# Visiting 32 experts in pairs of 256+64 or 192+128 rows, with 64-row parts as float32 column tiles, in place of blocks of 128 rows

**Profile.** One profiled execution on the slowest core, in us unless ns is written; L12 is line 12 of the kernel. 1 busy time (PEld: TensorE's weight loads), 2 busy tenths in 40 slices (PEclk: granted clock), 3 DMA queues, 4 the chain that ended last, 5 costly groups with the idle time before them and its releaser, 6 DMA issues.

```text
span 2702.5 us, 37407 instructions
## 1 busy us (share of the span) xinstructions
PE 2603.0 (96%) x12420; PEld 1936.0 (72%) x12420; DVE 2155.0 (80%) x2119; ACT 1589.9 (59%) x1635; POOL 621.6 (23%) x489
## 2 busy tenths in 40 slices
PE   6999998999989699999999999999999999999998
PEld 3765564555557578888778887888888888888885
DVE  1114356676757699999999999999999999999997
ACT  2212234444542277777777777777777777777774
POOL 0000041655662112222121112212112222111112
PEclk9999998999989799999999999999999999999999
DMA  7530031000113745542965999596669766859994
GB/s 273 210 110 1 25 89 69 5 7 3 34 44 117 251 138 197 195 146 69 358 208 189 381 382 375 189 348 239 204 202 365 254 217 217 279 196 388 383 382 153
DMA packets 229550, 533.19 MB, mean 197 GB/s; under 512 B 26897, under 2 KB 30386, under 8 KB 228370
## 3 DMA queue, kind: packets, MB, share of 16 engines
q1 hardware_dynamic: 212976, 482.23, 49.1%
q0 software_dynamic: 13680, 49.81, 7.8%
q10 hardware_dynamic: 2834, 0.36, 0.1%
HBM read 493.97 MB, written 38.37 MB: 197 GB/s over the span
## 4 chain that ended last, share of the span: by engine, by line
PE 60%; DMA 3%; issue 1%; DVE 1%; ACT 0%; POOL 0%; POOLq 0%; DVEq 0%; ACTq 0%
PE PS L1998 54%; PE PS L1991 3%; DMA acc_dram<-y,idxs 2%; PE PS L2010 1%; DMA xg<-h_dram,idxg 1%; PE PS L2079 1%; DVE wl L2199 0%; PE PS L2087 0%; DVE y L2251 0%; PE PS L2090 0%; DVE xTl L2192 0%; DVE hid L2222 0%; DVE hTl L2192 0%; ACT wh L2117 0%; DVE outs L2285 0%
## 5 line engine op out<-in xcount | busy, mean ns | idle before, releaser
L2199 DVE TENSOR_TENSOR wl<-w,wh 128x2048 fp32r<-128x2048 f32 x576 | 1289.9, 2286 | 9.8 <-ACT wh L2117 3.8
L2117 ACT ACTIVATE wh<-w 128x2048 fp32r<-128x2048 f32 x576 | 1103.7, 1917 | 299.2 <-PE PS L1998 289.6
L1998 PE MATMUL PS<-wh,xTh 128*128 128x512 f32 x1536 | 498.4, 406 | 2.0 <-DVE xTl L2192 2.0
L1998 PE MATMUL PS<-wl,xTh 128*128 128x512 f32 x1536 | 475.7, 391 | 0.0
L1998 PE MATMUL PS<-wh,xTl 128*128 128x512 f32 x1536 | 474.1, 390 | 0.0
L1966 POOL DMA_INDIRECT acc_dram<-y,idxs x47 | 172.6, 3672 | 984.8 <-DVE y L2251 961.2
L1998 PEld LDWEIGHTS PS<-wl,xTh 128*128 128x128 f32 x1536 | 288.8, 188 | 62.5
L1998 PEld LDWEIGHTS PS<-wh,xTl 128*128 128x128 f32 x1536 | 288.7, 188 | 62.3
L1998 PEld LDWEIGHTS PS<-wh,xTh 128*128 128x128 f32 x1536 | 285.9, 189 | 66.0 <-DVE wl L2199 2.9
L1998 PE MATMUL PS<-wh,hTh 128*128 128x512 f32 x768 | 251.6, 409 | 0.0
L1998 PE MATMUL PS<-wh,hTl 128*128 128x512 f32 x768 | 240.3, 394 | 0.0
(11 more groups left out here) (373 smaller groups left out, 3106.3 us busy)
## 6 DMA issues: line engine op xcount, KB each, us to landing
w<-in_w_gu_dram SPq DMA_DIRECT2D x512, 512.0 KB, 8.6
w<-in_w_down_dram SPq DMA_DIRECT2D x128, 1024.0 KB, 10.9
later_wmod<-in_w_mod_dram SPq DMA_DIRECT2D x8, 2048.0 KB, 8.0
wmod<-in_w_mod_dram SPq DMA_DIRECT2D x8, 1024.0 KB, 14.5
x<-in_x_dram SPq DMA_DIRECT2D x8, 512.0 KB, 3.6
rowm<-rowm_dram SPq DMA_DIRECT2D x16, 256.0 KB, 3.3
w_out<-in_w_out_dram SPq DMA_DIRECT2D x1, 4096.0 KB, 13.1
ox<-in_x_dram SPq DMA_DIRECT2D x8, 512.0 KB, 4.1
```

The lines of the kernel that those rows point to most:

```text
L1998: mm = pe.matmul(PS[:, bank + g, :], op[:, k, :], ws[slot][:, kk, g, :], start=(bank == DN and k == 0 and op is xs[0] and ws is whv), stop ...
L2117: act.activation(wh[c % SLOTS][:, :], w[c][:, :], ACT.Copy).then_inc(s_hi, 1)
L2199: dve.tensor_tensor(wl[c % SLOTS][:, :], w[c % NW][:, :], wh[c % SLOTS][:, :].bitcast(F32), ALU.subtract).then_inc(s_lo, 1)
```

**Old kernel.**

- median of 3 runs: 2703.12 us
- span of the profiled execution, first to last instruction: 2702.5 us
- PE busy: 2603.0 us, 96%
- DVE busy: 2155.0 us, 80%
- ACT busy: 1589.9 us, 59%
- POOL busy: 621.6 us, 23%
- moved by DMA: 533.19 MB, mean 197 GB/s

**Computes.**

```python
def routed_ffn(h, router_w, router_b, w_gu, b_gu, w_down, b_down):
    logits = (t @ router_w + router_b).astype(jnp.float32)
    top_logit, top_idx = lax.top_k(logits, TOP_K)          # TOP_K = 4 of N_EXPERTS = 32
    gates = jax.nn.softmax(top_logit, axis=-1)
    ...
    def expert_block(args):
        xb, e = args                                       # rows of one expert, D = 1024 wide
        gu = xb @ w_gu[e] + b_gu[e]                        # (1024, 2048)
        glu = jnp.minimum(gu[:, :D_FF], SWIGLU_LIMIT)
        lin = jnp.clip(gu[:, D_FF:], -SWIGLU_LIMIT, SWIGLU_LIMIT)
        return (glu * jax.nn.sigmoid(SWIGLU_ALPHA * glu) * (lin + 1)) @ w_down[e] + b_down[e]   # (1024, 1024)
```

**Modification.** The experts are ordered by their row counts (expert 0 is put last). Place by place the larger ones are paired with the smaller ones: 16 pairs, each of a big and a small visit. In 10 pairs the big visit has room for 192 rows (a part of 128 and a part of 64) and the small one for 128. In 6 pairs, those with the largest experts, the big visit has room for 256 rows (two parts of 128) and the small one for 64. Rows over the capacity go to extra blocks of 128 after the pairs, of which there are always at least two. For the counts above only the expert with 471 rows is over its 256, by 215 rows, which is two extra blocks. So there are 34 visits with 34 parts of 128 rows (10 + 10 + 12 + 2) and 16 parts of 64 rows (10 + 6).

All parts of a visit use a chunk while it is split once. A part of 128 rows is computed as before. A part of 64 rows is not split: it multiplies the float32 chunk as it was loaded, with 64 stationary columns, and the two halves of the 512 output columns go to partitions 0 to 63 and 64 to 127 of one PSUM bank (`gate_up` and `down`, with `part.half`). A visit with a 64-row part alone (`narrow`) has no splits at all. To make room, the rings have 3 slots instead of 4. GpSimd gathers one or two parts per visit before the additions of the visit that has just ended, and adds one or two parts. The loads of a chunk wait for its split where a visit only splits, and for its use where a visit has a 64-row part.

`phase_route` computes the places, capacities and extra blocks, and its tables are 82 blocks wide instead of 64. `phase_output` writes 2 more blocks of 128 zero rows into each of two DRAM arrays' padding, where there was one. The core of the diff, with indentation cut:

```diff
@@ constants and plan of visits
-NBLK = 64
+NV, NPAIR, NBIG = 2 * NE // 2, NE // 2, 6
+N192 = NPAIR - NBIG
+C_SPILL, NS = 3 * NPAIR, 34
+NBLK = C_SPILL + NS
+def visit_plan():
+    cap, col, visit = np.zeros(NE), np.zeros(NE), np.zeros(NE)
+    for r in range(NE):
+        small = NPAIR - 1 <= r < NE - 1
+        top = (r if r < NPAIR - 1 else NE - 2 - r) if r < NE - 1 else None
+        if r in (NPAIR - 1, NE - 1):
+            pair = 0
+        elif top < NBIG:
+            pair = top + N192
+        else:
+            pair = top - NBIG + 1
+        wide = pair >= N192
+        cap[r] = (64 if wide else 128) if small else (256 if wide else 192)
+        col[r], visit[r] = 3 * pair + 2 * small, 2 * pair + small
+    return cap, col, visit
@@ phase_output, SyncE: two more blocks of zeros, for padding rows
-    sp.dma_start(acc[TX], junk[:, :]).then_inc(s_pad, 16)
-    sp.dma_start(h2d[TX], junk[:, :]).then_inc(s_pad, 16)
+    for t in range(TX, TX + 2):
+        sp.dma_start(acc[t], junk[:, :]).then_inc(s_pad, 16)
+        sp.dma_start(h2d[t], junk[:, :]).then_inc(s_pad, 16)
@@ phase_route, VectorE: the place of every expert by its row count
+    chain.done(dve.scalar_tensor_tensor(out=key[:, :], in0=tot[:, :, TX - 1], scalar=float(NE), in1=grid[:, G_KEY:G_KEY + NE],
+                                        op0=ALU.mult, op1=ALU.add))
+    chain.done(dve.memset(key[:, 0:1], -1.0))
+    chain.done(dve.tensor_tensor(above[:, :, :], bc(key[:, :].unsqueeze(1), [P, NE, NE]), bc(key[:, :].unsqueeze(2), [P, NE, NE]), ALU.is_gt))
+    chain.done(dve.tensor_reduce(place[:, :], above[:, :, :], AX.X, ALU.add))
...
+    chain.done(dve.tensor_copy(capcol.rearrange("p a e -> p (a e)"), PS[:, 6, 0:2 * NE]))
+    cap, first_lane = capcol[:, 0, :], capcol[:, 1, :]
+    chain.done(dve.tensor_tensor(nb[:, :], tot[:, :, TX - 1], cap, ALU.subtract))
+    chain.done(dve.tensor_scalar(nbi[:, :], nb[:, :], 0.0, float(P - 1), ALU.max, ALU.add))
...
@@ phase_route, GpSimd: the first gathers
-    pool.indirect_dma_start(out=m.xg[:, :], out_offset=None, in_=a["h2"],
+    for p in range(2):
+        pool.indirect_dma_start(out=m.xg[p][:, :], out_offset=None, in_=a["h2"],
...
@@ phase_experts: parts of a visit (number, half, banks); slots
-SLOTS = 4
+SLOTS = 3
+WIDE = (Part(0, False, (0, 1), (4, 5), (0, 1), 0, 6), Part(1, False, (2, 3), (6, 7), (2, 3), 1, 7))
+MIXED = (Part(0, False, (0, 1), (4, 5), (0, 1), 0, 6), Part(1, True, (2,), (6,), (2,), 1, 7))
+FULL = (Part(0, False, (6, 7), (0, 1), (4, 5), 6, 7),)
+NARROW = (Part(0, True, (6,), (0,), (4,), 6, 7),)
+SPILL = (Part(0, False, (0, 1), (2, 3), (4, 5), 6, 7),)
+FOR_BIG, FOR_SMALL, FOR_SPILL = ((0, 1), (2, 3)), ((4,), (5,)), ((6,), (7,))
+N_SPLIT = 2 * N192 + NBIG
@@ SyncE: loads
+    with sp.Fori(0, N192) as i:
+        e = expert(sp, 2 * i + 1)
+        for c in range(NW):
+            sp.wait_ge(s_used, 2 * i * NW + (c + 1))
+            m.load_weights(sp, e, c, s_w[c])
+        e = expert(sp, 2 * i + 2)
+        for c in range(NW):
+            sp.wait_ge(s_lo, (2 * i + 1) * NW + (c + 1))
+            m.load_weights(sp, e, c, s_w[c])
...
@@ TensorE
+    def gate_up(part, c, kk):
+        b, k, s = part.second if c >= 4 else part.first, 2 * (c % 4) + kk, c % SLOTS
+        end = c % 4 == 3 and kk == 1
+        if part.half:
+            for u in range(2):
+                mm = pe.matmul(PS[64 * u:64 * u + 64, b[0], :], xTr[part.n][:, k, :], wrv[c][:, kk, :, Q * u:Q * u + Q], start=False, stop=end)
+            return mm
+        for x, ws in ((xTh, whv), (xTh, wlv), (xTl, whv)):
+            for g in range(2):
+                mm = pe.matmul(PS[:, b[g], :], x[part.n][:, k, :], ws[s][:, kk, g, :], start=False, stop=end and x is xTl)
+        return mm
+    def visit(v, split, parts, following, rows_in, y_before=4):
+        raw = split is None
+        pe.wait_ge(s_sel, v + 1)
+        pe.wait_ge(s_el, 4 * v + 1)
+        bias(parts[0], 0)
+        for c in range(NW):
+            if raw:
+                pe.wait_ge(s_w[c], landed(v, c))
+            else:
+                pe.wait_ge(s_lo, split * NW + (c + 1))
+            if c == y_before:
+                pe.wait_ge(s_y, v + 1)
+            if c == 2 and len(parts) == 1:
+                pe.wait_ge(s_el, 4 * v + 2)
+            if c == 4:
+                for part in parts:
+                    mm = bias(part, 1)
+                mm.then_inc(s_bias, 1)
+            if c == 8:
+                pe.wait_ge(s_el, 4 * v + 3)
+            if c == 10:
+                pe.wait_ge(s_el, 4 * v + 4)
+            for part in (parts if c % 2 == 0 else parts[::-1]):
+                if c == 0 and part.n == 1:
+                    pe.wait_ge(s_el, 4 * v + 2)
+                    bias(part, 0)
+                for kk in range(2):
+                    mm = down(part, c, kk) if c >= 8 else gate_up(part, c, kk)
+            mm.then_inc(s_used, 1)
+            if c == (6 if raw else 5):
+                pe.wait_ge(s_h, 2 * v + 1)
+                turn_hidden(parts, 0)
+            if c == (9 if raw else 8):
+                pe.wait_ge(s_h, 2 * v + 2)
+                turn_hidden(parts, 1)
+            if c == 9 and following:
+                pe.wait_ge(s_xg, rows_in)
+                turn_rows(following, 0)
+            if c == 10 and following:
+                turn_rows(following, 1)
+    with pe.Fori(0, N192) as i:
+        visit(2 * i, 2 * i, MIXED, FOR_SMALL, 48 * i + 16)
+        visit(2 * i + 1, 2 * i + 1, FULL, FOR_BIG, 48 * i + 48)
+    with pe.Fori(N192, NPAIR) as i:
+        visit(2 * i, i + N192, WIDE, FOR_SMALL, 48 * i + 16)
+        visit(2 * i + 1, None, NARROW, FOR_BIG, 48 * i + 48)
...
@@ ScalarE: a split waits for its slot
+        def this(c):
+            split(c, v, v * NW + (c - SLOTS + 1))
...
@@ VectorE: a narrow visit
+        hidden(NARROW, 0, v, before)
+        columns(NARROW, v, col)
+        selector(v)
+        keep_hidden(0, NARROW[0].lower)
+        hidden(NARROW, 1, v, before)
+        split(0, n_split * NW + 1)
+        keep_hidden(1, NARROW[0].upper)
+        turn_kept(xT, 0, WIDE, FOR_BIG[0], n_eh)
+        split(1, n_split * NW + 2)
+        turn_kept(xT, 1, WIDE, FOR_BIG[1], n_eh + 2)
+        result(NARROW, v)
+        split(2, n_split * NW + 3)
```

More of the change, by code:

```diff
@@ L1 @@
+from collections import namedtuple
 from contextlib import contextmanager
@@ L1997, in product, with bias @@
+                def bias(part, j):
+                    b = part.second if j else part.first
+                    if part.half:
+                        both = m.bias3.rearrange("r (g n) -> r g n", g=2)
+                        for u in range(2):
+                            mm = pe.matmul(PS[64 * u:64 * u + 64, b[0], :], sel[:, 0:64], both[:, :, H * j + Q * u:H * j + Q * u + Q], start=True, stop=False)
+                    else:
                         for g in range(2):
-                            mm = pe.matmul(PS[:, bank + g, :], op[:, k, :], ws[slot][:, kk, g, :],
-                                           start=(bank == DN and k == 0 and op is xs[0] and ws is whv),
-                                           stop=(last and op is xs[1]))
@@ new lines, in down @@
+                def down(part, c, kk):
+                    b, k, s = part.down, 2 * (c - 8) + kk, c % SLOTS
+                    begin, end = k == 0, k == KD - 1
+                    if part.half:
+                        for u in range(2):
+                            mm = pe.matmul(PS[64 * u:64 * u + 64, b[0], :], hTr[part.n][:, k, :], wrv[c][:, kk, u, :], start=begin, stop=end)
+                        return mm
+                    for x, ws in ((hTh, whv), (hTh, wlv), (hTl, whv)):
+                        for g in range(2):
+                            mm = pe.matmul(PS[:, b[g], :], x[part.n][:, k, :], ws[s][:, kk, g, :],
+                                           start=begin and x is hTh and ws is whv, stop=end and x is hTl)
+                    return mm
@@ new lines, in _, with silus, visit, ahead @@
+                rows_kept(1, MIXED, FOR_BIG[1], 2)
+                split(1, 0, None)
+                split(2, 0, None)
+                def silus(parts, j, before):
+                    for p, part in enumerate(parts):
+                        n = Q if part.half else H
+                        act.wait_ge(s_g, before + (len(parts) * j + p + 1))
+                        act.activation(hid[p][:, 0:n], hid[p][:, 0:n], ACT.Silu).then_inc(s_sg, 1)
+                def visit(v, parts, before, following, banks, next_split):
+                    def this(c):
+                        split(c, v, v * NW + (c - SLOTS + 1))
+                    def ahead(c):
+                        if next_split:
+                            split(c, v + 1, v * NW + (NW + c - SLOTS + 1))
+                    this(3)
@@ new lines, in narrow @@
+                def narrow(v, before):
+                    silus(NARROW, 0, before)
+                    silus(NARROW, 1, before)
+                    split(0, v + 1, None)
```

(36 more changed lines are left out.)

519 lines of the change are left out of this document (290 added, 229 removed).

**Predicted.** TensorE was taken to bound the visits, with VectorE only 1.5 us behind. A stage of 1641.2 us against 1716.4 (-75.2) and +9 for routing gave -66 from the 2702.5 span: 2637 us, range 2606 to 2684.

**Outcome.** Change in run time: -2.5%.

The changed kernel takes 2642.4 us (median of 4 runs, 2641.1 to 2643.6) beside 2704.1 us for the kernel before on the same chip (4 runs): a ratio of 0.9754, 95% interval 0.9722 to 0.9787. It is 62 us faster; the forecast was 2637.0 in a range of 2606 to 2684. Run again beside the last experiments, on another chip, it took 2642.9 us (5 runs) beside 2697.0 us for the kernel before (9 runs): a ratio of 0.9799, interval 0.9785 to 0.9812, so 54 us there.

A forecast was written before the change was run, and what follows sets the result against it.

The forecast's parts named there:

- The 0.6: Whole kernel: the median of the runs was put 0.6 us above the profiled span, 2636.5 becoming 2637.
- Parts of 128 rows, 35.65 us: Expert stage: each such part keeps its matmuls, biases and transposes, so 34 x 35.65 = 1212.1 us.
- the pair of tiles, 0.86 us: 64-row parts: two column tiles run side by side, 0.86 us for each of 24 k-steps, 20.6 us.
- Edges, 0.175 us: Each change between full-width float32r and column-tiled float32 work costs 0.175 us, about 0.35 a group.
- The stalls, 2 us a visit, 24 in all: Visits with a single 128-row part: TensorE waits for splits on three slots, in 10 small visits and 2 extra blocks.
- it overdraws the room by 1.0 us, twice a visit: VectorE's hidden step of 2.03 us exceeds the 1.0 us of room that three slots leave a split.
- the upper bound of the stalls: Rival, chance 0.11: ScalarE's Silu and copies add to the split waits, 5 us a visit, 2673 us in all.
- Narrow visits: The 6 visits with a 64-row part alone: 24.0 us each, 144 us together.
- Sum of the stage: Expert stage: 1212.1 + 258 + 144 + 0.9 + 24 + 2.2 = 1641.2 us, against 1716.4 before.
- slow start, idle turns, the two extra visits: Stage: 2.2 us for slow first matmuls, 0.9 for turning a missing part, extra blocks at 35.65 plus 2 of waits.
- Routing, +9: Before the stage: new VectorE rows and a second gather delay the first matmul to 961.2, bounds +4 and +14.
- Weights behind narrow visits, GpSimd: nothing: Stage: transfers and GpSimd cost nothing; rival, chance 0.04: late weights, up to 10 us at 6 places, 2697 us.

The follow-up runs named there:

- narrow-order: Changed kernel with VectorE making the second hidden tile ahead of split 0 in narrow visits: 2637.9 us.
- eight-group: Changed kernel with eight groups of the largest kind (256+64 rows) in place of six: 2634.3 us.
- the two runs on the tiles: Changed kernel with both column halves of 64-row parts in one column tile, 2963.3 us; separately, with the second half left out, 2645.0 us.
- three-slot kernel: Kernel before with three slots for split weights instead of four, steps put where slots come free: 2899.1 us beside 2699.8.
- split 6 first: Changed kernel with ScalarE doing split 6 ahead of the first Silus in visits of one part: 2629.0 us.
- second-stall run: Changed kernel; in one-full-part visits split 9 precedes VectorE's second hidden step, split 10 the second Silu, the tile turns after chunk 9: 2652.2 us.
- four edits: Changed kernel with eight large groups, split 6 ahead of the Silus, hidden tile ahead of split 0, second bias beside its part's matmuls: 2615.5 us.
- all edits together: Changed kernel with the four edits and also the reordering of the second-stall run: 2612.2 us.

**Why the prediction was right.**

The predicted 2637.0 us was 5.4 under the median. By the profiled execution: the stage is 3.0 us longer than forecast, the first matmul 0.6 earlier, the tail 1.6 longer (35.6 against 34.0; I had costed it at nothing), and the median lies 2.2 us above the span, not 0.6. That is 5.6, with 0.2 of rounding. The tail's 1.6 us is clock, not work: in its first 11.5 us the kernel before ran at a granted clock of 1.00, the changed one at 0.85, and the narrow-order and eight-group kernels, whose tails ran at 1.00 there, took 34.1 us. The 0.6 was a wrong term: it set the span of one execution against the median of others, and every execution on record takes 1.8 us or more beyond its own span. And the gain by itself, 66 us in the forecast, was 62 on one chip and 54 on the other; what sets the kernel before 7 us apart between the two is not known.

```profile
2668.50:2680.00 11.50, 11.50 (x33) 5.44 (x32) 7.53 (x8) 5.41 (x12) 2.50 (x9) 1.00 0.00 0
```

```profile
2604.60:2616.00 11.40, 11.40 (x28) 5.77 (x28) 6.23 (x7) 4.26 (x10) 1.73 (x9) 0.85 0.00 0
```

- **Parts of 128 rows, 35.65 us, and the pair of tiles, 0.86 us.** Right. Both came from the earlier trace rows, and the two runs on the tiles show 0.856 and that half the work takes the same time. The shape standing in another phase of the same kernel was worth more than any argument.
- **Edges, 0.175 us.** Right: 0.33 to 0.37 a group, against 0.35.
- **The stalls, 2 us a visit, 24 in all.** The size was right (23.8 us of waits), the mechanism half of it. The step "it overdraws the room by 1.0 us, twice a visit" treats both hidden steps as VectorE's. For the second it holds. The first went through ScalarE's queue, where the Silu stands ahead of a split; I had that only as the upper bound of the stalls. The room was wrong too: I left out the biases and transposes (6.35 us, not 5.46) and added the hidden step to ScalarE's half of the split, beside which it can run. That 0.8 and 1.2 make the 2.0 of 1.0 and 1.0 is in part luck. With the restart the two cost about 1.0 and 1.4 us, so 29 rather than 24.
- **Narrow visits.** I gave the hidden tile of a 64-row visit no wait. It stood behind split 0 on VectorE, 0.8 us in each of 6, 4.6 in all, and the narrow-order run got it back. Such an order could have been read from the code: what is queued ahead of the instruction that TensorE waits for next. The narrow visit's own work was about 0.4 us less than taken, so the pair comes to 95.66 against 95.3.
- **Sum of the stage.** 10 x 0.27 us in mixed and full, 6 x 0.36 in wide and narrow make +4.9; the stage is only 3.0 longer, so about 2 us of other terms (slow start, idle turns, the two extra visits) were taken too high. I did not take them apart.
- **Routing, +9.** The first matmul came 8.4 us later, by errors that cancel: the phases before ended 3.0 us sooner in this execution, which is luck, and from the scan to the first matmul it took 11.4 us more, not 9. The rows that answer to the earlier trace rows:

```profile
916.00 0.69 DVE L1838 TENSOR_TENSOR_SCAN tot<-resets,PS 128x256 f32<-128x256 f32 x1 [1.06 <-PE PS L1799]
...
917.14 2.21 DVE L1844 TENSOR_TENSOR above<-key 128x1024 f32<-128x1024 f32 x1
...
925.94 1.22 DVE L1868 TENSOR_TENSOR ohc<-oh,rank 128x1024 f32<-128x1024 f32 x1
...
946.77 1.18 POOL L1779 DMA_INDIRECT xg<-h_dram,tokens  x1 [4.89 <-DVE tokens L1903]
948.26 0.95 POOL L1779 DMA_INDIRECT xg<-h_dram,tokens  x1 [0.30 <-issue]
...
954.71 1.53 PE L2112 MATMUL PS<-ident,xg 128*128 128x128 f32 x6 [9.95 <-PEq L1751]
```

```profile
xg<-h_dram,tokens POOLq DMA_INDIRECT x2, 4.8
```

  VectorE's new rows took 6.1 us from the scan to `ohc` more than before (5.5 forecast), and from the scan to the first gather's start it is 8.3 more, as forecast. The second gather started at 948.26, not 951, and the first two gathers land in 4.8 us (median), not in the 7.3 of those that run beside the weights' stream. Against that, TensorE restarted 6.4 us behind the second gather's start, at 954.7, and from there to the first matmul it took 5.8 us, where I allowed 3.2. That was under the kernel before's own 4.8 (947.26 to 952.07), and I had 8 transposes where two parts have 16. The earlier trace rows were the wrong rows for a gather with the queues idle.
- **Weights behind narrow visits, GpSimd: nothing.** Right: no wait of TensorE on a chunk or on a gather in the stage, and the stage before had three waits on a gather, 3.6 us, and they are gone. The cover that I named for routing, SyncE's wait for the last weights, was 10.8 us instead of 11.7, so routing's growth did not use it up.

```profile
SPq L1759 <- DMA w<-in_w_down_dram: 10.8, 1, 10.8
```

**What to carry to other kernels.**

Before pricing a stall by the busy time of the engine that ends it, write down what stands ahead of that instruction in each in-order queue of the chain; here a Silu in front of a split that did not need it cost 1 us in each of 12 visits. A busy share taken over two unlike visits (74% for VectorE) says little of the one that stalls (87%). A second, smaller array mode pays when its work stands in groups: count the groups, at 0.35 us each, not the instructions. And price a new shape by the same shape elsewhere in the same trace, from group start to group start.

**What the runs showed of the hardware.**

- **The clock fell behind the longer wait.** With waits of 0.8 and 1.2 us in a visit the granted clock stayed at 1.00; behind the wait of 1.9 us in the three-slot kernel it fell towards the 1.2 GHz level in 32 of 48 visits (0.62 in the visit shown), and the next 12 matmuls took 4.2 to 4.6 us; in the other 16 visits they took 3.04 behind the same wait. A stall priced by its waits alone, 2.6 us a visit, was priced at two thirds of its 4.1. The Trainium skill, TensorE: Matmul & The Clock Gate, Part 1: The HAM clock gate, says that the throttled clock is the default and that activity releases it; the trace agrees in direction, and shows that the same wait can go either way.
- **The end of the program may run at 1.2 GHz throughout.** In the changed kernel's profile the clock in the output phase is 0.83 to 1.00 while TensorE works. In some executions the mean clock of the whole is 0.971 to 0.976 instead of 0.978 to 0.983 and the time 15 to 19 us longer: 1 of 6 of the narrow-order run, 2 of 5 with split 6 first, 4 of 5 of the second-stall run, 1 of 6 with four edits, 2 of 5 with all, 1 of the 11 of the kernel before that ran beside the first of these, and none of the changed kernel's nine. In the four such executions that were profiled the clock stood at 0.50 for the last 45 to 48 us, and TensorE was busy in all but the last ten of them. So 5 us won in a stage can be hidden by 16 lost in a phase that the edit doesn't touch, and only the stage's own length showed it. That the last visit's waits decide it would fit the second-stall run, whose longest wait is 1.4 us, but all edits together have that wait too and fell in 2 of 5; no run tests it, and it stays open.
- **One VectorE row of two operands took 2.21 us, a like one 1.2.** `above` (1024 elements a partition) began 0.13 us behind a GpSimd addition of 1.26 us; `ohc`, of the same size with GpSimd idle, took 1.22. But `rowsel`, also of that size, took 1.21 (at 939.53) although a GpSimd multiplication of 2.20 us began 0.15 us behind it. So running side by side doesn't make a row long; of these, only the one that began second was. The Trainium skill, GPSIMD Engine Reference, Specifications, says that GpSimd's access to on-chip memory contends with VectorE instructions that have two inputs there. The trace fits for `above`; no run took GpSimd's work away to show it.
